# A decoder layer's memory attention with its output made turned, and its probabilities divided on GpSimd

### Which function is being tuned?

```python
def _mem_attn(q, mem, w_mkv):            # 4 heads of 64, 256 memory tokens
    kv = mem @ w_mkv
    km = kv[..., :MEM_W].reshape(B, N_MEM, MEM_HEADS, MEM_DH)
    vm = kv[..., MEM_W:].reshape(B, N_MEM, MEM_HEADS, MEM_DH)
    qh = q.reshape(B, T, MEM_HEADS, MEM_DH)
    s = jnp.einsum('bthd,bmhd->bhtm', qh, km).astype(jnp.float32) * (MEM_DH ** -0.5)
    p = jax.nn.softmax(s, axis=-1)
    o = jnp.einsum('bhtm,bmhd->bthd', p, vm.astype(jnp.float32))
    return o.reshape(B, T, MEM_W)

def _layer(x, mem, w_in, w_a2, b_a, gla_nw, w_mkv, w_out, ln_g, ln_b):
    proj = x @ w_in                       # 1024 -> 3088 columns
    gq, gk, gv, gg, ga, sq, sk, sv, sg, mq, mg = _split_cols(proj)
    ...
    o_mem = _mem_attn(mq, mem, w_mkv)
    mix = jnp.concatenate([o_gla * jax.nn.silu(gg), o_sb * jax.nn.silu(sg),
                           o_mem * jax.nn.silu(mg)], axis=-1)
    return _layer_norm(ALPHA * x + mix @ w_out, ln_g, ln_b)
```

### Which lines change?

The exponentials are divided by their sums before they are turned: GpSimd multiplies the 128x1024 tile of probabilities by the inverse sums, in place. VectorE takes the reciprocals of the first tile in the midst of `multiply(1)`, and those of the second after its last overlay, ahead of the split of "next". In the output's products the 64 value columns of a head are stationary and the turned probabilities move, so the output comes out as channels by tokens, two heads above each other on the partitions; VectorE copies it out of PSUM. The late turning of the memory output on TensorE is gone. In `after_own` the turning of the second tile's probabilities stands behind the first 12 products, and ScalarE makes the second sigmoids ahead of the copy of the turned probabilities.

```diff
@@ -65,9 +65,21 @@
     return ((hi, x_hi), (hi, x_lo), (lo, x_hi))
 
 
-def scale_memory(nc, mem_out, sums, inverse, s):
-    return nc.vector.tensor_tensor(mem_out[:, s, :].rearrange("p (h d) -> p h d", d=DH), sums.rearrange("p (h d) -> p h d", d=DH),
-                                   inverse[:, s, :].rearrange("p (h a) -> p h a", a=1).to_broadcast([P, MEM_H, DH]), ALU.mult)
+def scale_probs(nc, probs, inverse, s):
+
+    return nc.gpsimd.tensor_tensor(probs, probs, inverse[:, s, :].rearrange("p (h a) -> p h a", a=1).to_broadcast([P, MEM_H, N_MEM]),
+                                   ALU.mult)
+
+
+def sum_memory(nc, out, probsT, vm):
+
+    for a in range(MEM_H // 2):
+        for b in range(MB):
+            for half in range(2):
+                h = 2 * a + half
+                last = nc.tensor.matmul(out[half * DH:(half + 1) * DH, a * P:(a + 1) * P], vm[:, b, h * DH:(h + 1) * DH],
+                                        probsT[:, h * MB + b, :], start=(b == 0), stop=(b == MB - 1))
+    return last
 
 
 def project_own(nc, block, sem, pre_loaded, ins, ident, later, ones, x_hi, x_lo, x_raw, wk, wvka, q_both, k_both, k_lo, v_both, gate, gv, qs, att, kd,
@@ -150,8 +162,8 @@
         g_copied, diffs, own_made, fac_done, m_done = (sem(n) for n in ("g_copied", "diffs", "own_made", "fac_done", "m_done"))
         spread_done, lev_ready, pair_set, overlaid, plain_laid, turned, natural = (sem(n) for n in (
             "spread_done", "lev_ready", "pair_set", "overlaid", "plain_laid", "turned", "natural"))
-        s_ready, max_done, top_done, exp_done, pt_ready, pt_done, mo_ready, inv_done = (sem(n) for n in (
-            "s_ready", "max_done", "top_done", "exp_done", "pt_ready", "pt_done", "mo_ready", "inv_done"))
+        s_ready, max_done, top_done, exp_done, probs_scaled, pt_ready, pt_done, mo_ready, inv_done = (sem(n) for n in (
+            "s_ready", "max_done", "top_done", "exp_done", "probs_scaled", "pt_ready", "pt_done", "mo_ready", "inv_done"))
 
         def item_loaded(name):
 
@@ -285,6 +297,9 @@
             pool.wait_ge(made, 5)
             pool.wait_ge(*item_split("mem"))
             nc.gpsimd.memset(spread, 0.0).then_inc(spread_set, 1)
+            for s in range(TILES):
+                pool.wait_ge(inv_done, s + 1)
+                scale_probs(nc, probs[s], inverse, s).then_inc(probs_scaled, 1)
 
         @block.scalar
         def _(act):
@@ -475,18 +490,20 @@
                 dve.wait_ge(max_done, s + 1)
                 nc.vector.tensor_scalar(top[:, s, :], top[:, s, :], -SCALE, None, ALU.mult).then_inc(top_done, 1)
 
-            def take_memory(s):
+            def invert_sums(s):
                 dve.wait_ge(exp_done, s + 1)
                 nc.vector.reciprocal(inverse[:, s, :], total[:, s, :]).then_inc(inv_done, 1)
-                if s == 0:
-                    dve.wait_ge(inv_done, 1)
-                    dve.wait_ge(mo_ready, 1)
-                    scale_memory(nc, mem_out, mo_ps[0], inverse, 0)
+
+            def take_memory():
+                dve.wait_ge(mo_ready, 1)
+                nc.vector.tensor_copy(mem_out[:, 0, :], mo_ps[0])
 
             def multiply(s):
                 dve.wait_ge(fac_done, s + 1)
                 dve.wait_ge(*unit_taken("gq"))
                 for l, c in enumerate(LEVELS):
+                    if s and l == 4:
+                        invert_sums(0)
                     view = blocks(fac[s][:, l, :], c)
                     nc.vector.tensor_tensor(view, roles(s, c), view, ALU.mult)
                 if s == 0:
@@ -582,10 +599,10 @@
             take("sk")
             overlay(1, PLAIN, 4)
             maxima(1)
-            take_memory(0)
+            take_memory()
             overlay(1, 4, NL + 1)
+            invert_sums(1)
             split_item("next")
-            take_memory(1)
 
         @block.tensor
         def _(pe):
@@ -674,7 +691,7 @@
                 last.then_inc(s_ready, 1)
 
             def turn_probs(s):
-                pe.wait_ge(exp_done, s + 1)
+                pe.wait_ge(probs_scaled, s + 1)
                 pe.wait_ge(made, 5)
                 for j in range(MEM_H * MB):
                     last = nc.tensor.transpose(wide_ps[:, j // 4, j % 4 * P:(j % 4 + 1) * P],
@@ -687,11 +704,7 @@
 
                 if s == 0:
                     pe.wait_ge(natural, 1)
-                for j in range(MEM_H * MB):
-                    h, b = j // MB, j % MB
-                    last = nc.tensor.matmul(mo_ps[s][:, h * DH:(h + 1) * DH], probsT[:, j, :], vm[:, b, h * DH:(h + 1) * DH],
-                                            start=(b == 0), stop=(b == MB - 1))
-                last.then_inc(mo_ready, 1)
+                sum_memory(nc, mo_ps[s], probsT, vm).then_inc(mo_ready, 1)
 
             def level_bank(s, b):
                 pe.wait_ge(spread_done, 4 * s + b + 1)
@@ -762,7 +775,7 @@
             run("gv0", 1)
 
         return {"overlaid": (overlaid, TILES * LAID), "levels_read": (lev_ready, 5 * TILES), "taken": (act_taken, len(ACT_TAKES)), "split": item_split("next"), "split_first": item_split("next", 0),
-                "inverse": (inv_done, TILES), "exps": (exp_done, TILES), "turned": pt_ready, "copied": pt_done, "summed": mo_ready}
+                "inverse": (inv_done, TILES), "probs": (probs_scaled, TILES), "turned": pt_ready, "copied": pt_done, "summed": mo_ready}
 
 
 def place(nc, base):
@@ -859,7 +872,6 @@
     v_ps, kt_ps, k_ps, zs, tb = bank[:, 0, :], bank[:, 1, :], bank[:, 2, :], bank[:, 3:5, :], bank[:, 5, :]
     ob = bank[:, 6:8, :].rearrange("p b (h t) -> p (b h) t", t=OWN)
     v1_ps = s_ps = bank[:, 1, :].rearrange("p (i c) -> p i c", i=TILES)
-    mem_ps = bank[:, 0, :].rearrange("p (s c t) -> p s c t", s=TILES, c=2)
     cum, logit = bank[:, 2, :], bank[:, 3:5, :]
     MT_BANKS = (5, 0, 6, 7)
     mt = lambda k: bank[:, MT_BANKS[k // 2], k % 2 * W:(k % 2 + 1) * W]
@@ -910,7 +922,7 @@
     wt_rounded, wt_done, av_done = sem("wt_rounded"), sem("wt_done"), sem("av_done")
     near_rounded, near_split = sem("near_rounded"), [sem("near_split_dve"), sem("near_split_pool")]
     low_set, low_turned, low_rounded, low_done = (sem(n) for n in ("low_set", "low_turned", "low_rounded", "low_done"))
-    stick_copied, stick_added, stick_gated, mem_turned, mem_gated = (sem(n) for n in ("stick_copied", "stick_added", "stick_gated", "mem_turned", "mem_gated"))
+    stick_copied, stick_added, stick_gated, mem_gated = (sem(n) for n in ("stick_copied", "stick_added", "stick_gated", "mem_gated"))
     v1_ready, v1_taken = sem("v1_ready"), sem("v1_taken")
 
     xn_loaded = [sem(f"xn_loaded{s}") for s in range(3)]
@@ -1277,8 +1289,8 @@
 
         act.wait_ge(*own_done["overlaid"])
         sigmoids(0)
+        sigmoids(1)
         copy_probs()
-        sigmoids(1)
         for n in range(NUNIT):
             j, h = divmod(n, SB_H)
             if n + 2 < NUNIT:
@@ -1454,9 +1466,9 @@
                                     ).then_inc(stick_gated, 1)
 
         def gate_memory():
-            dve.wait_ge(mem_turned, 1)
+            dve.wait_ge(gate_taken, NG)
             view = gate[:, :, GLA_H + 2:KC, :]
-            nc.vector.tensor_tensor(view, mem_ps, view, ALU.mult).then_inc(mem_gated, 1)
+            nc.vector.tensor_tensor(view, mem_out[:, :, :].rearrange("p s (c t) -> p s c t", t=P), view, ALU.mult).then_inc(mem_gated, 1)
 
         def log_decay(p, part=1):
             cols, s = columns(p, part), p % 2
@@ -1575,8 +1587,7 @@
                 weights(n + 1)
             if n == 0:
                 dve.wait_ge(own_done["summed"], TILES)
-                dve.wait_ge(*own_done["inverse"])
-                scale_memory(nc, mem_out, late_ps, inverse, 1)
+                nc.vector.tensor_copy(mem_out[:, 1, :], late_ps)
             if n == NUNIT - 1:
                 take_gate(NG - 1)
                 log_decay(0, 0)
@@ -1745,18 +1756,14 @@
             last.then_inc(z_ready, 1)
 
         def turn_probs():
-            pe.wait_ge(*own_done["exps"])
+            pe.wait_ge(*own_done["probs"])
             for j in range(MEM_H * MB):
                 last = nc.tensor.transpose(bank[:, 6 + j // 4, j % 4 * P:(j % 4 + 1) * P], probs[:, j // MB, j % MB * P:(j % MB + 1) * P], ident[:])
             last.then_inc(own_done["turned"], 1)
 
         def memory_output():
             pe.wait_ge(own_done["copied"], TILES)
-            for j in range(MEM_H * MB):
-                h, b = j // MB, j % MB
-                last = nc.tensor.matmul(late_ps[:, h * DH:(h + 1) * DH], probsT[:, j, :], vm[:, b, h * DH:(h + 1) * DH],
-                                        start=(b == 0), stop=(b == MB - 1))
-            last.then_inc(own_done["summed"], 1)
+            sum_memory(nc, late_ps, probsT, vm).then_inc(own_done["summed"], 1)
 
         def turn(n):
             pe.wait_ge(w_done, n + 1)
@@ -1854,7 +1861,7 @@
             pe.wait_ge(kd_split, through(p, 1 - i if p == 0 else 1))
             for k in ks:
                 if p == 0 and i and k % 2 == 0:
```

(12 more changed lines are left out.)

### What does the profiler show before the change?

How to read it: one execution, slowest core, us unless ns; L and a number is a source line. 1 busy time by engine, 2 the same in 40 slices (tenths; PEclk the granted TensorE clock), 3 DMA queues, 4 the chain that set the end, 5 groups by cost and what they waited for, 6 DMA issues and landing times.

```text
span 365.0 us, 7133 instructions; the slowest of 8 cores (363.5 to 365.0 us)
## 1 busy us (share of the span) xinstructions
PE 354.8 (97%) x2852; PEld 346.1 (95%) x2852; DVE 278.8 (76%) x500; ACT 215.5 (59%) x417; POOL 63.7 (17%) x67
## 2 busy tenths in 40 slices
PE   8999999999999999999999999999999999999991
PEld 7899999999999999999999999999998999999881
DVE  3768999685887666877677777968997888796556
ACT  3677879774555444454444645447498898691322
POOL 8601000031000000000000005507641424100002
PEclk9999999999999999999999999999999999999998
DMA  7998333311030110301103002323378587630003
GB/s 188 293 275 285 123 118 117 115 62 67 4 117 1 59 57 2 117 0 37 81 2 118 0 16 102 122 110 115 118 239 277 211 312 262 199 117 2 0 2 115
DMA packets 7822, 41.56 MB, mean 114 GB/s; under 512 B 988, under 2 KB 1518, under 8 KB 3822
## 3 DMA queue, kind: packets, MB, share of 16 engines
q1 hardware_dynamic: 7358, 40.59, 32.5%
q10 hardware_dynamic: 432, 0.52, 0.4%
HBM read 40.06 MB, written 1.05 MB: 113 GB/s over the span
## 4 chain that ended last, share of the span: by engine, by line
PE 79%; DVE 8%; DMA 7%; ACT 3%; issue 1%; SPq 0%; DVEq 0%
PE bank L1729 37%; PE bank L1862 11%; PE bank L1928 6%; PE bank L645 5%; PE bank L1777 4%; PE bank L1766 3%; DMA gate<-in_w_own 3%; PE bank L1743 2%; DMA x_raw<-in_w_mem 2%; PE bank L1744 2%; PE bank L1846 2%; PE bank L709 2%; DMA x_raw<-in_first 2%; DVE store L445 1%; PE bank L1886 1%
## 5 line engine op out<-in xcount | busy, mean ns | idle before, releaser
L1729 PE MATMUL bank<-wvka_hi,x_hi 128*128 128x272 f32 (+1 forms) x224 | 65.2, 291 | 0.0
L1729 PE MATMUL bank<-wvka_hi,x_lo 128*128 128x272 f32 (+1 forms) x224 | 64.0, 286 | 0.0
L1729 PE MATMUL bank<-wvka_lo,x_hi 128*128 128x272 f32 (+1 forms) x224 | 63.8, 285 | 0.0
L1110 ACT ACTIVATE keep<-bank 128x512 f32<-128x512 f32 x28 | 16.8, 599 | 50.2 <-PE bank L1744 50.2
L1428 DVE TENSOR_TENSOR wT_lo<-bank,wT_hi 128x512 fp32r<-128x512 f32 (+1 forms) x32 | 21.5, 673 | 32.1 <-ACT wT_hi L1141 31.9
L1729 PEld LDWEIGHTS bank<-wvka_hi,x_lo 128*128 128x128 f32 x224 | 42.3, 189 | 0.0
L1729 PEld LDWEIGHTS bank<-wvka_hi,x_hi 128*128 128x128 f32 x224 | 42.3, 189 | 0.0
L1729 PEld LDWEIGHTS bank<-wvka_lo,x_hi 128*128 128x128 f32 x224 | 42.3, 189 | 0.0
L1141 ACT ACTIVATE wT_hi<-bank 128x512 fp32r<-128x512 f32 (+1 forms) x32 | 18.7, 585 | 35.6 <-PE bank L1766 35.4
L1412 DVE TENSOR_TENSOR_SCAN prod<-keep,carry 128x256 f32<-128x256 f32 x56 | 38.9, 735 | 0.0
L1729 PE MATMUL bank<-x_hi,wk_hi 128*128 128x256 f32 x128 | 36.9, 288 | 0.0
(11 more groups left out here) (331 smaller groups left out, 1116.2 us busy)
## 6 DMA issues: line engine op xcount, KB each, us to landing
x_raw<-in_xT SPq DMA_DIRECT2D x7, 1024.0 KB, 5.4
x_raw<-in_x_pre SPq DMA_DIRECT2D x5, 1024.0 KB, 6.5
x_raw<-in_w_gate SPq DMA_DIRECT2D x4, 1024.0 KB, 5.4
wo_raw<-in_w_out SPq DMA_DIRECT2D x4, 1024.0 KB, 9.7
x_raw<-in_w_gv SPq DMA_DIRECT2D x3, 1024.0 KB, 6.9
x_raw<-in_w_own SPq DMA_DIRECT2D x4, 512.0 KB, 10.3
x_raw<-in_w_mem SPq DMA_DIRECT2D x2, 1024.0 KB, 6.8
x_own<-in_x_pre SPq DMA_DIRECT2D x2, 1024.0 KB, 7.4
```

Source lines behind the costliest of these rows:

```text
L1110: last = nc.scalar.activation(buf[:, s], z, ACT.Sigmoid, scale=scale)
L1729: last = nc.tensor.matmul(out, a, b, start=start, stop=stop)
```

### How fast was the old version?

| what | value |
|---|---|
| time, median of 3 runs (their spread) | 366.62 us (366.04 to 408.24) |
| span of the profiled execution, slowest core | 365.0 us |
| spans of the 8 cores | 363.5 to 365.0 us |
| TensorE matmul busy | 354.8 us (97%) |
| VectorE busy | 278.8 us (76%) |
| ScalarE busy | 215.5 us (59%) |
| GpSimd busy | 63.7 us (17%) |
| chain that ended last, by engine | TensorE 79%, VectorE 8%, DMA 7%, ScalarE 3% |

### What did the forecast say?

The prediction took TensorE to bound the kernel where the change acts. It summed +1.3 + 2.0 - 0.5 = +2.8 us, less some slack, to 368.8 us, with a range of 366.2 to 371.0 us.

### Did it help?

The edit cost 0.6% of the run time.

The kernel after takes 369.41 us (median of 8 runs) against 366.82 us for the kernel before (8 runs beside it): ratio 1.006, with a 95% interval of 1.0042 to 1.0078, so 1.5 to 2.9 us slower. The median takes a few disturbed runs of either kernel in; the ratio leaves them out.

What follows compares the result with a forecast made beforehand.

Steps and rivals of the forecast that it cites:

- slack of which it named no place: Unlocated slack that may take up a part of the summed +2.8 us, leaving a forecast of 368.8 us.
- GpSimd holds VectorE up for nearly its own pass: At both tiles' divisions, GpSimd's 128x1024 pass, priced at 2.40 us, delays VectorE's SBUF work by nearly its own length.
- The sign: Whole kernel: slower, by a sum of +2.8 us less some slack; within 2% was given 0.96.
- First tile, +1.3 us by way of a late split: VectorE's split of "gv0" ends near 65.0 us, not 62.76, so TensorE waits about 1.3 us for its products.
- Second tile, +2.0 us: The division collides with the split begun at 75.98 us; TensorE waits about 2.0 us more for split or divided probabilities.
- The output's products stay equal in price: TensorE's products for the memory output stay as many and were priced as equal, so no time was credited.
- The late turning's 0.5 us come back: Dropping TensorE's late turning of the output, 0.66 us with its overlap, was credited with 0.5 us.
- The rival: the two engines leave each other alone, 366.1 us: No mutual hold-up, or VectorE keeps its turn: both divisions hide behind TensorE's products, 366.1 us; no separate chance given.

### Why was the prediction right on the time, and where its steps were not?

The main cause: GpSimd's two passes of 128x1024, the divisions, stop VectorE's work on SBUF while they run. With both left out, TensorE's way through the changed stretch (from the turning of the first tile's probabilities to the first turning of stick-breaking weights) fell from 25.18 to 23.03 us, where the kernel before needed 23.48. With GpSimd working on a scrap tile that nobody waits for, the way was 25.18 again. So the hold-up costs 2.15 us and the rest of the change gains 0.45: +1.70 us on the way, inside the 1.5 to 2.9 us by which the kernel was timed slower (366.82 to 369.41 us, ratio 1.006).

The prediction said 368.8 us, as +1.3 for the first tile, +2.0 for the second and -0.5 for the late turning, and took about 0.6 us off that sum of 2.8 for slack of which it named no place. Step by step:

- **GpSimd holds VectorE up for nearly its own pass.** Right, and it carried the forecast, though the pass was shorter than the 2.40 us assumed. Three multiplications that took 1.12 us without the division took 2.83 with it, 1.71 us more, under a pass of 1.98 us; the split of the next tokens' input took 4.03 us in place of 2.33, 1.70 more. The sign came from one row of the profile before: a VectorE subtraction of two SBUF operands that took 3.14 us beside a 2.40 us GpSimd subtraction, where it takes about 1.2 alone. The Trainium skill says as much under "SBUF — State Buffer", section "SBUF: two separate sides": VectorE and GpSimd share a port pair under an exclusive lock, which a VectorE operation with two SBUF inputs also needs. By that rule the first tile is held up for most of GpSimd's 1.98 us; the trace agrees with 1.71.
- **First tile, +1.3 us by way of a late split.** Too small: it cost 1.67 us (13.28 us without the divisions to 14.95 from the turning to the first stick-breaking scores). The prediction followed one consumer of VectorE's delay, the split of "gv0", for which TensorE did wait about a microsecond longer. The other route was the longer one: VectorE's last multiplication releases ScalarE's spreading of the queries, on which the copy of the turned probabilities, the keys and the overlays follow, up to the scores. That chain takes 15.7 us with and without the divisions and has no slack, so 1.67 of VectorE's 1.71 us arrived. The prediction took TensorE for the only bound of this stretch; in the kernel before, this chain was a quarter of a microsecond behind it.
- **Second tile, +2.0 us.** Too large: it cost 0.47 us (9.75 to 10.22 us). The prediction let GpSimd's pass stand between TensorE and its next products. In fact VectorE had begun the split when GpSimd came, so the first half was ready in time and GpSimd waited (its span is 2.78 us, not 1.98); then 12 products of TensorE covered most of the pass. What arrived is the wait for the split's second half, which took 2.92 us in place of 1.22: with the pass on the scrap tile, where no turning waits for probabilities, the second tile cost the same 0.47 us.
- **The output's products stay equal in price.** Wrong. A tile's group fell from 1.73 to 1.02 us in the chain of waits, because the new products run in pairs, two heads on the two halves of the partitions: two start 0.01 us apart and the next pair 0.11 us later, the distance at which single products followed each other before. A load of 64 stationary columns also takes 137 ns where one of 128 columns takes 192; which of the two sets the pace was not tried. The Trainium skill's page "TensorE: Matmul & The Clock Gate", section "LDWEIGHTS (loading the stationary operand)", has the load's time go with the columns of the stationary operand; the two rows agree in their order, though 137 ns is more than half of 192. Of the 1.3 us for two tiles little arrived: the kernel without divisions gained 0.45 us on the way, since the first tile's saving ended in a wait for VectorE and the new order took 0.39 us ahead of the second tile's output. Of those 0.39 us, 0.24 are a pause between the scores and the first 12 products: these start 0.1 us after the first half of VectorE's split ends, and before, the turning stood in between and covered that wait. The other 0.15 us are not traced to a cause.
- **The late turning's 0.5 us come back.** Wrong. With four such turnings added to the kernel after, nothing changed (368.40 us, ratio to before 1.006 as without them): at that place TensorE waits for VectorE in any case.
- **The rival: the two engines leave each other alone, 366.1 us.** It did not happen. Where on one core VectorE did keep its turn, GpSimd's pass took 5.25 us and TensorE waited for the probabilities instead; the way was shorter by 0.2 us only.

So the sign was understood and the near hit is in part luck. The hold-up was priced at 3.3 us where it costs 2.15, and the credits at 0.5 where they are 0.45, from another source than the one named; the sum of 2.8 came down to 2.2 by the unplaced slack. The timed ratio gives about 2.2 us as well, but the way explains 1.70 of it. Another 0.3 us lie outside the cores' spans: the time of an execution exceeds the span of its slowest core by 1.67 to 1.80 us in every execution of the kernel before with spans on record, and by 1.99 to 2.12 us in every one of the kernel after and its four variants, the one without divisions included. No run shows where they come from.

### What carries over to other kernels?

Before an elementwise pass is moved to an idle GpSimd, look at what VectorE does in that stretch: if it works SBUF to SBUF, the pass costs VectorE nearly its full length, even when nobody waits for its result, and a consumer behind VectorE gets it unless it has slack. Follow a delay along all of its consumers, since the one that TensorE waits for first need not be the longest. Work taken off an engine with 97% busy time is worth nothing where the next wait is for another engine: look at the wait right behind it.

### What did the runs show of the hardware?

- What VectorE can do beside GpSimd depends on its operands. In the kernel after, beside a GpSimd subtraction from 262.42 to 267.03 us, an operation that reads PSUM kept its usual 0.68 us, while a copy of 128x2 between SBUF tiles took 2.91 us and ended as GpSimd did:

```profile
262.42 4.61 POOL L1069 TENSOR_TENSOR wk_lo<-x_raw,wk_hi 128x2048 fp32r<-128x2048 f32 x1 [2.97 <-ACT wk_hi L1161]
263.44 0.68 DVE L1452 TENSOR_TENSOR low_t<-bank,low_t 16x512 fp32r<-16x512 f32 x1 [0.61 <-ACT low_t L1175]
264.15 2.91 DVE L1420 COPY prod<-carry 128x2 f32<-128x2 f32 x1
```

- The engine that waits can be GpSimd as well: its pass of 128x1024 took 1.98 us when VectorE was in short operations, 2.78 us when VectorE had just begun a subtraction of 128x1024, and 5.25 us on the one core where VectorE kept going through the split of "gv0". The pass itself is the same in all three: in 63 of the 64 passes (two on each of 32 cores) it ended 1.75 to 1.76 us after the VectorE instruction that it found running, and in the 64th, the long one, 1.75 us after the split of "gv0". In those last 1.75 us of the long pass VectorE's overlays, which read PSUM, took 0.72 and 0.73 us, as they do elsewhere (0.73 to 0.75).
- Small float32 products with the values: 16 with 128 stationary and 64 moving columns took 1.73 us, one every 0.11 us. 16 with 64 stationary and 128 moving columns, their outputs on the two halves of the partitions in turn, took 1.02 us, a pair every 0.11 us.
